# Hybrid SSD and gated-linear-attention decoder layer: decay sums made once per half, and a new order of weight loads, norms and the last tile

## The edit

The sums of dt A, their exps and their negatives are made once per half (`DE`), and the running sums also with heads on the partitions (`AT`), which go to DRAM. Each chunk loads them back, one row of 1024 values broadcast to all 128 partitions (`LDa`); GpSimd adds a mask of 0 and -1e30, and ScalarE takes eight exps of 128 columns, each with the negative sum of its token as bias. The masked product `GTm` is gone; `scm` reads PSUM. Weight loads are spaced (`spread`); norms and the scans' first input loads stand at other places of the list; the first scan is merged also over the first part of the projection behind it; two of the five sample-state buffers share room with other buffers. In the last `FB` group and the final norm the last 512 columns are two tiles of 256.

```diff
@@ -164,7 +167,9 @@
 NOB = 8
 OB_GATES, OB_XBC, OB_END = (0, 1, 2, 3, 6, 7), (0, 1, 2, 3, 4, 5), (0, 1, 2, 3)
 TH, SC, PA = (4, 5), (6, 7), (6, 7, 8, 9)
-TILES = [[(0, 384), (384, 384), (768, 384)], [(1152, 512), (1664, 512)]]
+
+TILES = [[(0, 384), (384, 384), (768, 384)], [(1152, 512), (1664, 512), (1664, 256), (1920, 256)]]
+NTILE = [3, 2]
 BASE = [0, 1152]
...
@@ -248,10 +257,10 @@
         if ti > 0:
             part.insert(2, ("GA", h, ti - 1))
         if ti == nt - 1:
-            part += [("DT", h), q[0], ("GA", h, ti), ("DU", h)] + nxt[:1] + [q[1]] + nxt[1:2]
+            part += [("DT", h), q[0], ("GA", h, ti), ("DU", h)] + nxt[:1] + [q[1], ("DE", h)] + [("AT", h, c) for c in range(0, len(CHUNKS[h]), 4)] + nxt[1:2]
         else:
             part += q
-        out += ahead(part, norms(ti + 1), 3) if ti + 1 < nt else part
+        out += ahead(part, norms(ti), 3)
 
     xb = [(cc, ti) for cc in range(8) for ti in range(nt)]
     zg = [("TM", h, w, c) for w in "zg" for c in CHUNKS[h]]
@@ -272,17 +281,23 @@
             out.append(("XH", h) + xb[k + 1])
         if k >= 3:
             out.append(("XF", h) + xb[k - 3])
+        if k == n // 2:
+            out += nxt[10:11]
+        if k == n and nxt:
+            out += [("LDa", 0), ("LDqkb", 0), ("LDv", 0)]
         upto = len(other) * min(k + 1, n) // n
         out += other[done:upto]
         done = upto
         if k >= n:
             out += late[:1]
             late = late[1:]
-    return out + nxt[2:] + late
+    if not nxt:
+        return out
+    return out + [("LDxc", 0)] + nxt[2:10] + late[:2] + nxt[11:] + [("LS", q) for q in range(3)] + late[2:] + [("LDz", 0), ("LDg", 0)]
 
 
 def sample_slots():
-    s = [[("R", 0), ("gq1", 0)], [("seg", 0), ("gq2", 0)], [("xs", 0), ("scm", 0), ("LDqkb", 1)], [("xd", 0)],
+    s = [[("R", 0), ("gq1", 0)], [("seg", 0), ("gq2", 0)], [("xs", 0), ("scm", 0), ("LDqkb", 1), ("LDa", 1)], [("xd", 0)],
          [("att", 0), ("om0", 0)], [("SQa", 0)]]
     for q in range(1, 16):
         s.append([("SQa", q), ("SQb", q - 1)])
...
@@ -351,31 +365,54 @@
     return out
 
 
+SPACING, SOON = 9000, 16
+
+
 def make_order():
-    nA, nB = len(TILES[0]), len(TILES[1])
+    nA, nB = NTILE
     none = lambda ti: []
     o = norm(0, 0, 0)
-    o += ffn_units(0, 0, lambda ti: norm(0, 0, ti), lambda ti: norm(1, 0, ti))
+    o += ffn_units(0, 0, lambda ti: norm(0, 0, ti + 1) if ti + 1 < nA else [], lambda ti: norm(1, 0, ti))
     o.insert(o.index(("N1", 0, 0, nA - 1)) + 1, ("AX",))
-    o += proj_units(0, lambda ti: norm(1, 0, ti) if ti == nA - 1 else [], norm(0, 1, 0))
-    u = ffn_units(0, 1, lambda ti: norm(0, 1, ti), lambda ti: norm(1, 1, ti))
-    u += proj_units(1, lambda ti: norm(1, 1, ti), [])
-    o += merge(u, rec_slots(0, 8))
+    o += proj_units(0, lambda ti: norm(1, 0, nA - 1) if ti == 0 else [], norm(0, 1, 0) + norm(0, 1, 1)[:2])
+    u = ffn_units(0, 1, lambda ti: norm(0, 1, 1)[2:] if ti == 0 else [], lambda ti: norm(1, 1, ti))
+    pu = proj_units(1, lambda ti: norm(1, 1, 1) if ti == 0 else [], [])
+    k = pu.index(("XH", 1, 0, 0))
+    o += merge(u + pu[:k], rec_slots(0, 8)) + pu[k:]
+    o += [("LD" + w, CHUNKS[1][0]) for w in ("a", "qkb", "xc", "z", "v", "g")]
     o += wo_units(0, lambda ti: norm(2, 0, ti))
-    u = ffn_units(1, 0, lambda ti: norm(2, 0, ti) if ti == nA - 1 else [], none)
-    i = u.index(("FA", 1, 0, 0, 0, 1))
+    u = ffn_units(1, 0, lambda ti: norm(2, 0, nA - 1) if ti == 0 else [], none)
     o += merge(u, rec_slots(1, 9))
     o += wo_units(1, lambda ti: norm(2, 1, ti))
     fin = lambda h, ti: [("YS", h, ti), ("Y1", h, ti)] + [("Y2", h, ti, kc) for kc in range(8)]
-    u = ffn_units(1, 1, lambda ti: norm(2, 1, ti), lambda ti: fin(1, ti))
+    u = ffn_units(1, 1, lambda ti: norm(2, 1, 1) if ti == 0 else [], lambda ti: fin(1, ti), (0, 2, 3))
     fins = []
     for ti in range(nA):
         fins += fin(0, ti)
     k = len(u) // 8
     n = len(u) - 60
     o += u[:k] + weave(u[k:n], fins) + u[n:]
-    o += fin(1, nB - 1)
+    o += fin(1, 3)
     return o
+
+
+def spread(order, slots, first_use, last_use):
+
+
+    freed = {}
+    for s in range(len(slots) - NR):
+        freed.setdefault(last_use[s], []).append(s + NR)
+    out = [("WL", s) for s in range(NR)]
+    pending, since = [], 0
+    where = {u: k for k, u in enumerate(order)}
+    for k, u in enumerate(order):
+        out.append(u)
+        since += cost(u)
+        pending += freed.get(u, [])
+        while pending and (since >= SPACING or where[first_use[pending[0]]] - k < SOON):
+            out.append(("WL", pending.pop(0)))
+            since = 0
+    return out
...
+                    x.then_inc(sem["pe"], 1)
+
+                def DE(i, h):
+                    cs = CHUNKS[h]
+                    n = len(cs)
+                    b = bank(i["pe"])
+                    at.wait_ge("dv", i["du"])
+                    for k, m in enumerate((TRI, UU, OO)):
+                        o = b[:, 72 * k:72 * k + 8 * n]
+                        if h == 0:
+                            mm(o[:, 0:8], m[0], dtA[:, 0, :])
+                            x = mm(o[:, 8:], m[1], gd[:, 80:72 + 8 * n])
+                        else:
+                            x = mm(o, m[1], gd[:, 72:72 + 8 * n])
+                    if h == 0:
+                        x = mm(b[:, 256:384], ones_f, rhq)
+                    x.then_inc(sem["pe"], 1)
+
+                def AT(i, h, c):
+                    b = bank(i["pe"])
+                    at.wait_ge("dv", i["du"])
+                    for k, ch_ in enumerate(CHUNKS[h][c:c + 4]):
+                        x = mm(b[0:8, 128 * k:128 * k + 128], dtA[:, c + k, :], TRI[min(ch_, 1)])
                     x.then_inc(sem["pe"], 1)
 
@@ -865,22 +953,8 @@
 
 
                 def seg(p):
-                    k = min(p, 1)
-                    at.wait_ge("R", p + 1)
-                    at.wait_ge("attT", p)
-                    at.wait_ge("t1", 2 * p)
-                    at.wait_ge("mtg", 4 * p)
-                    mm(Rk[0][:, 0:512], UU[k], t12[:, 0:512]).then_inc(sem["segm"], 1)
-                    mm(Rk[1][:, 0:512], UU[k], t12[:, 512:1024]).then_inc(sem["segm"], 1)
                     at.wait_ge("mix", p)
                     at.wait_ge("ldxc", 16 * (p + 1))
-                    dtA = dtT[:, p, 8:16]
-                    mm(Rk[2][:, 0:8], TRI[k], dtA)
-                    mm(Rk[2][:, 8:16], UU[k], dtA)
-                    mm(Rk[2][:, 16:24], OO[k], dtA)
-                    if p == 0:
-                        at.wait_ge("rhq", 1)
-                        mm(Rk[2][:, 384:512], ones_f, rhq)
                     for g in range(2):
                         x = mm(Rk[2][:, 128 + 128 * g:256 + 128 * g], xc[:, 4 + g, :], xc[:, 6 + g, :])
...
@@ -900,8 +974,10 @@
                     x.then_inc(sem["yi"], 1)
 
                 def y(p):
-                    at.wait_ge("decT", 2 * p + 2)
+                    at.wait_ge("attT", p)
                     yin(p, Rk[0])
+                    at.wait_ge("t1", 2 * p)
+                    at.wait_ge("mtg", 4 * p)
                     at.wait_ge("STb", p - 1)
                     at.wait_ge("zero", 3)
                     for g in range(2):
...
                     act(d, d, AF.Ln, bias=1.0).then_inc(sem["ac"], 1)
 
+                def DE(i, h):
+                    cs = CHUNKS[h]
+                    n = len(cs)
+                    b = Dk[i["pe"] % 4]
+                    at.wait_ge("pe", i["pe"] + 1)
+                    for k in range(3):
+                        act(E3[:, cs[0]:cs[-1] + 1, 8 * k:8 * k + 8], v3(b[:, 72 * k:72 * k + 8 * n], n), AF.Exp).then_inc(sem["ac"], 1)
+                    act(nac[:, cs[0]:cs[-1] + 1, :], v3(b[:, 0:8 * n], n), AF.Copy, scale=-1.0).then_inc(sem["ac"], 1)
+                    if h == 0:
+                        act(decS, b[:, 256:384], AF.Exp).then_inc(sem["ac"], 1)
+
+                def AT(i, h, c):
+                    n = 128 * len(CHUNKS[h][c:c + 4])
+                    o = free(i, "ob")
+                    at.wait_ge("pe", i["pe"] + 1)
+                    e.copy(out=o[0:8, 0:n], in_=Dk[i["pe"] % 4][0:8, 0:n]).then_inc(sem["ac"], 1)
+
...
@@ -1153,16 +1245,12 @@
 
                 def seg(p):
                     at.wait_ge("yi", p)
-                    for g in range(2):
-                        at.wait_ge("segm", 2 * p + g + 1)
-                        act(dec[:, g * 512:g * 512 + 512], Rk[g][:, 0:512], AF.Exp).then_inc(sem["decT"], 1)
-                    at.wait_ge("gtm", p + 1)
-                    at.wait_ge("t1", 2 * p)
-                    at.wait_ge("xdtw", p)
-                    at.wait_ge("dST", p - 1)
-                    act(E3, Rk[2][:, 0:24], AF.Exp).then_inc(sem["E3"], 1)
-                    if p == 0:
-                        act(decS, Rk[2][:, 384:512], AF.Exp).then_inc(sem["decS"], 1)
+                    at.wait_ge("R", p + 1)
+                    at.wait_ge("ac", P.dec_ready[p])
+                    for h in range(8):
```

(109 more changed lines are left out.)

131 lines of the change are left out of this document (71 added, 60 removed).

## The computation

```python
def layer(x):
    x = x + 0.5 * ffn(rms(x, g_ffn1), w_ffn1_in, w_ffn1_out)   # SwiGLU, 1024 -> 2 * 2816 -> 1024
    z, xbc, dt, q, k, v, g, gk = split(rms(x, g_mix) @ w_in)
    y = ssd(silu(conv(xbc)), softplus(dt + dt_bias), -exp(a_log))   # 8 heads, state 64 x 128
    o = gla(q, k, v, log_sigmoid(gk @ w_gk2 + b_gk) / 16)           # 4 heads
    x = x + concat(rms(y * silu(z)), rms(o) * silu(g)) @ w_out
    return x + 0.5 * ffn(rms(x, g_ffn2), w_ffn2_in, w_ffn2_out)
# and at the end y = rms(x, g_final)

def ssd_step(s, xc, dtc, bc, cc):          # one chunk
    acum = cumsum(dtc * a)
    decay = exp(where(i >= j, acum_i - acum_j, -inf))
    y = (cc @ bc.T * decay) @ (xc * dtc) + (cc @ s) * exp(acum)
    s = s * exp(acum_last) + (bc * exp(acum_last - acum)).T @ (xc * dtc)
```

## Where the time went without the edit

| what | value |
|---|---|
| time, median of 3 runs | 1520.48 us (lowest 1520.13) |
| profiled execution, time | 1522.64 us |
| profiled execution, span of the slowest core | 1521.1 us (all cores 1505.2 to 1521.1) |
| TensorE matmul busy | 1399.8 us, 92% of the span |
| VectorE, ScalarE, GpSimd busy | 880.2, 502.5, 339.4 us |
| granted TensorE clock of the cores, mean | 0.971 to 0.979 |
| DMA | 164.50 MB in 104162 packets |
| chain that ended last | PE 78%, DVE 6%, DMA 6%, issue 4%, ACT 3% |

### One profiled run, no edit

One profiled execution on the slowest core, in us unless ns is written; L12 is line 12 of the kernel. 1 busy time (PEld: TensorE's weight loads), 2 busy tenths in 40 slices (PEclk: granted clock), 3 DMA queues, 4 the chain that ended last, 5 costly groups with the idle time before them and its releaser, 6 DMA issues.

```text
span 1521.1 us, 25271 instructions; the slowest of 8 cores (1505.2 to 1521.1 us)
## 1 busy us (share of the span) xinstructions
PE 1399.8 (92%) x7785; PEld 739.8 (49%) x7859; DVE 880.2 (58%) x1651; ACT 502.5 (33%) x1119; POOL 339.4 (22%) x475
## 2 busy tenths in 40 slices
PE   4899999999978989898887988999999998999995
PEld 2466666545434444444433445666666653444442
DVE  3454545647747756575754656676667655546446
ACT  4301011358633232233354644323232323322113
POOL 1000000000224444443410211443333410000000
PEclk9999999999989999999999999999999999999998
DMA  9734434257768853546256853454536343466342
GB/s 206 183 56 72 77 55 74 47 118 155 178 173 199 200 108 82 101 89 112 50 91 140 193 124 67 93 111 82 100 75 115 70 86 52 91 122 130 59 77 111
DMA packets 104162, 164.50 MB, mean 108 GB/s; under 512 B 25936, under 2 KB 61664, under 8 KB 104032
## 3 DMA queue, kind: packets, MB, share of 16 engines
q0 software_dynamic: 26784, 86.16, 35.4%
q1 hardware_dynamic: 77248, 76.72, 16.3%
HBM read 210.91 MB, written 38.09 MB: 164 GB/s over the span
## 4 chain that ended last, share of the span: by engine, by line
PE 78%; DVE 6%; DMA 6%; issue 4%; ACT 3%; POOL 1%; SPq 0%; DVEq 0%; ACTq 0%; POOLq 0%
PE pd L765 72%; PE pr L765 5%; DMA b_x<-xT 2%; DVE b_xn L1246 2%; DMA b_ring<-wst 1%; ACT b_buf L1011 1%; DVE b_buf L1246 1%; POOL b_t L1496 1%; ACT L1011 1%; DMA b_mixed<-st_ssd 1%; ACT b_rstd L1011 1%; DMA qkb_t<-b_buf 1%; DMA b_qkb<-qkb_t 0%; DMA zg_t<-b_buf 0%; DVE b_mtok L1246 0%
## 5 line engine op out<-in xcount | busy, mean ns | idle before, releaser
L765 PE MATMUL pd<-b_xn,b_ring 128*128 128x384 bf16 (+2 forms) x4003 | 785.7, 353 | 45.6 <-DVE b_xn L1246 25.1
L765 PEld LDWEIGHTS pd<-b_xn,b_ring 128*128 128x128 bf16 x4040 | 397.1, 99 | 408.5 <-issue 85.4
L765 PE MATMUL pd<-b_gT,b_ring 128*128 128x384 bf16 (+1 forms) x1738 | 331.5, 347 | 2.8 <-DVE b_x L1246 1.5
L1506 POOL DMA_DIRECT2D b_ring<-wst x186 | 103.7, 558 | 943.4 <-PE pd L765 907.4
L1011 ACT ACTIVATE b_buf<-pd 128x384 f32<-128x384 f32 (+1 forms) x274 | 147.2, 540 | 503.0 <-PE pd L765 497.4
L1246 DVE SCALAR_TENSOR_TENSOR b_buf<-b_buf,pd 128x384 f32<-128x384 f32 (+1 forms) x220 | 133.4, 607 | 283.4 <-ACT b_buf L1011 282.9
L765 PEld LDWEIGHTS pd<-b_gT,b_ring 128*128 128x128 bf16 x1760 | 169.7, 98 | 147.2 <-issue 2.6
L1246 DVE SCALAR_TENSOR_TENSOR b_x<-pd,b_x 128x384 f32<-128x384 f32 (+1 forms) x320 | 190.9, 608 | 77.2 <-PE pd L765 75.1
L1243 DVE TENSOR_TENSOR b_gT<-b_buf,pd 128x384 bf16<-128x384 f32 (+1 forms) x220 | 133.7, 608 | 52.3 <-PE pd L765 39.0
L1246 DVE SCALAR_TENSOR_TENSOR b_xn<-b_x,b_pv,b_rstd 128x384 bf16<-128x384 f32 (+1 forms) x120 | 75.5, 684 | 36.4 <-ACT b_rstd L1011 34.2
L765 PE MATMUL pd<-b_ring,b_xn 128*128 128x512 bf16 x395 | 91.7, 379 | 1.1 <-issue 0.2
(11 more groups left out here) (143 smaller groups left out, 1068.4 us busy)
## 6 DMA issues: line engine op xcount, KB each, us to landing
b_ring<-wst POOLq DMA_DIRECT2D x120, 512.0 KB, 7.3
b_ring<-wst POOLq DMA_DIRECT2D x32, 384.0 KB, 4.8
b_ring<-wst POOLq DMA_DIRECT2D x32, 320.0 KB, 4.6
zg_t<-b_buf SPq DMA_DIRECT2D x34, 256.0 KB, 6.0
b_qkb<-qkb_t SPq DMA_DIRECT2D x17, 384.0 KB, 3.8
yT<-b_buf SPq DMA_DIRECT2D x24, 192.0 KB, 4.4
b_xc<-xc_t SPq DMA_DIRECT2D x17, 256.0 KB, 5.4
b_zs<-zg_t SPq DMA_DIRECT2D x17, 256.0 KB, 3.0
```

Source lines behind the costliest of these rows:

```text
L765: return e.matmul(out, lhsT=lhsT, rhs=rhs, start=start, stop=stop)
L1506: e.dma_start(out=slotv(s)[:, 0:cols], in_=wst_d[src, :, 0:cols]).then_inc(sem["w%d" % (s % NR)], 16)
```

## Forecast, written ahead of the run

The prediction took TensorE, busy 92% of the span, to bound the kernel. Decay, waits, tail and grown scan waits summed as 1520.5 - 35 - 15 - 5 + 6 = 1471.5 us; it predicted 1470 us, range 1450 to 1495.

## Timing with the edit

Faster: a run takes 1.2% less time than it did.

| what | before | after |
|---|---|---|
| time, median | 1520.31 us | 1501.15 us (1498.98 to 1503.56) |
| ratio to before | 1 | 0.9876, 95% interval 0.9856 to 0.9895 |
| span of the slowest core, and the median of the 8 cores | 1521.1, 1515.9 us | 1500.8, 1491.6 us |
| TensorE matmul busy, slowest core | 1399.8 us | 1370.8 us |
| granted TensorE clock of the cores | 0.971 to 0.979 | 0.965 to 0.972 |

What follows compares the result with a forecast made beforehand.

Steps and rivals of the forecast that it cites:

- Work taken off TensorE shortens the path nearly one for one: In both scans, removing float32 decay matmuls of 34.3 and 14.0 us, less the added sums, saves net 35 us.
- waits in the scans that grow: With less TensorE work between chunk steps, some waits inside the scans grow, costing an estimated 6 us.
- The estimate for what is added: On TensorE, 17 transposed sums cost 8.5 us and about 9 sums of up to 72 columns at most 4.5.
- The forecast of 15 us less waiting: On TensorE, earlier norms and spaced weight loads give back about 12 and 3 us of waits.
- The tail: After TensorE's last dense matmul, 256 columns instead of 512 make every step shorter, saving 5 us.
- What was feared: Broadcast load, mask addition and exps arrive late; TensorE stands 4 us longer in 17 chunks: 1539 us; slower had chance 0.04.

## Review

### Why the prediction was wrong

**The direction was right, the size was not: 1501 us and not 1470, outside the range of 1450 to 1495.** The main cause is that the removed TensorE work was not worth its length. The change takes 48.3 us of float32 matmuls out of the two scans. With the same matmuls put back into the changed kernel, on constants and unused, it took 13.7 us more (ratio to the old kernel 0.9966 and not 0.9876), 16.6 us more in the stage with the second scan and 0.4 us more in that with the first, where TensorE was idle less and its clock was higher by about as much as the matmuls took.

**"Work taken off TensorE shortens the path nearly one for one" is the step that failed.** It was argued from TensorE's 92% busy time, and only 6 us were set against it for waits in the scans that grow. In the first scan the steps of a chunk follow so closely that the transposes at the end of one chunk and the first product of the next stand side by side in TensorE's order, on the same PSUM bank, with ScalarE's copy between them. The float32 matmuls had stood in that gap. Without them TensorE waited 7 times, 15.0 us in all and not 2.6, and after a wait of 3.04 us the granted clock was 0.55 for a stretch in which 16 matmuls took 5.30 us and not 3.62. Over the eight prompt chunks of the first scan the float32 matmuls, put back, make 21.2 us. With them TensorE was idle 19.7 us and not 31.4, and the lower clock cost an estimated 1.7 us and not 11.1 (length times one minus the mean granted clock), so the stretch took 250.2 us with them and 251.2 without. With the product issued one slot later the wait fell to 1.4 us and the kernel was 11 us faster than the changed one (ratio 0.9806); putting the float32 matmuls into this version cost 22.7 us. That shows the clash, and that it is not all: the wait for VectorE's product of x and dt rose by 4.3 us. What sets the period of the first scan after that was not isolated.

**The second scan, with nine slots for each chunk where the first has eight, has no such clash.** Its stage fell from 337.1 to 313.7 us. 16.6 us of that are the float32 matmuls of eight chunks, whose rows, put back, make 45.1 / 17 * 8 = 21.2 us; the rest, 6.8 us, comes from the other parts of the change and was not taken apart, though the wait for normalised inputs there was 3.7 us before and at most 0.3 after.

**The estimate for what is added was right in length, 12 us against 13.** The once-per-half sums need the softplus, which goes through ScalarE and VectorE, and TensorE stood 5.4 and 5.6 us for it. These are hardly an added cost: the kernel before waited 3.8 and 6.9 us at the same places (core 2). With the sums issued later they waited no more, and other instructions waited as long: 0.9865, no gain.

**The forecast of 15 us less waiting came out as about 9, and new waits took more than that.** The wait for normalised inputs fell by 8 us and that for weights by 1. But the first scan's loads were put between the last stores of the projection, on one in-order queue. The load of `xc` was held up by stores that had not landed, while the DMA engines were busy 0.92 of the time; the stores behind it started 14 us late, ScalarE had no free buffer for up to 12.3 us, and TensorE stood 11.8 and 7.3 us (core 2). With the loads behind the stores the kernel was 11 us faster than the changed one (ratio 0.9801). How much of that is the order in the queue and how much the earlier traffic of the loads was not separated.

**The tail had the wrong sign.** The narrow last tile was to save 5 us. The part behind TensorE's last matmul did shrink, from 16.4 us without the split to 11.7, but in front of it a group of 256 columns ends in 0.71 us and TensorE then stands 0.95 us and more for VectorE, and over the last 40 us before TensorE's last group the granted clock was 0.91 and not 1.00. Up to the last matmul the split cost 9.5 us. With the last 512 columns in one piece the changed kernel was 6 us faster (ratio 0.9837).

**What was feared did not happen.** No wait of TensorE or ScalarE for the broadcast load or the mask shows among the costly ones: the load lands in 7.1 us (median of core 2), a chunk ahead, and the eight short exps take 2.44 us.

The sum with the measured terms: -14 for the float32 matmuls and not -48; +12 for the new sums, their length and not a measured price; +11 for the loads among the stores; +6 and not -5 for the split. These make +15, and the rest of the change, earlier norms, a faster decay chain (the waits for `b_t` and `b_xdt` in the first scan were 11.9 us before and 3.7 after), wider merging, must then have brought some 34 us. This remainder is a difference, not a measurement. The terms were measured one at a time and needn't add, and which part of the change brought it stays open.

### What to carry to other kernels

Before removing work from a busy in-order engine, look at what stands directly behind it: if the next instruction waits for another engine's answer to the one before, the work was filler, and only what exceeds that answer is won; the gap it leaves can also cost clock in the work behind it. Price it cheaply by putting the old work back unused. When loads are moved ahead in a queue that also carries stores, ask which of their waits the stores will inherit; and before cutting a last tile in two, compare the engine that empties the banks with the shorter matmul group.

### What was not expected of the hardware

- A wait of 3.04 us behind short transposes was followed by a stretch at a granted clock of 0.55; a wait of 1.96 us at 613 us of the same core was not: 12 matmuls behind it took 2.75 us, full speed. The 16 behind a wait of 1.99 us on core 0 took 5.30. So the second price of an idle gap is sometimes 1.7 us and sometimes nothing. Over the 8 cores the clock fell behind 12 of 24 waits of 1.96 to 2.25 us and behind all 16 of 3.04 us, but also behind all 8 of 1.35 us at the scan's last chunk. With the float32 matmuls put back these waits were at most 1.3 us, and the matmuls behind them all ran at full speed.
- The recorded busy time of float32 matmuls is more than they add to the path. The put-back rows make 21.2 us for the eight chunks of the second scan, and the stage grew by 16.6: TensorE's busy time in it grew by 17.8 (311.5 to 329.3), so records overlap with their neighbours', and its idle time fell by 1.2. The Trainium skill, "Perfetto Trace Analysis", section "Tensor Engine Instruction (MATMUL, LD_WEIGHTS)", says that TensorE's end times are computed and not observed; overlapping records agree with this, but no run here shows that it is the reason.
- A kernel with more idle time on TensorE, about 120 us against 108, ran at a lower mean clock: 0.965 to 0.972 after, 0.974 to 0.981 with the unused matmuls put back.
